# A hybrid attention and expert block on one core: single weight loads at the end, a plain write of the normalised tokens, a later turn of the expert biases

### What is the reference?

```python
x = x + token_mixer(rms_norm(x, g_attn), ...)
h = rms_norm(x, g_ffn)
logits = h @ w_router + b_router             # (256, 32), top 4 of each token, softmax over them
# for each expert e, on the tokens that chose it:
gu = h_e @ w_gu[e] + b_gu[e]                 # w_gu[e]: 1024 x 2048 float32, 8 MB
gate, up = minimum(gu[:, :1024], 7), clip(gu[:, 1024:], -7, 7)
y_e = ((up + 1) * gate * sigmoid(1.702 * gate)) @ w_down[e] + b_down[e]   # 1024 x 1024, 4 MB
x = x + sum over experts of weight_e * y_e
out = rms_norm(x, g_final)
```

### What was edited?

Three places change. The 20 chunks 168 to 187, which ten transfers of 4 MB filled, are loaded by one transfer of 2 MB each, so that the last 24 chunks are loaded without pairs (two of them still in halves); each waits for its own slot. ScalarE writes `hn` in the order of `x`, and the gather reads each tile of 128 columns in steps of four. PE turns the expert biases after the second sum of the logits instead of before it, with four filling products behind it instead of six.

```diff
-    def in_fours(v):
-        return v.rearrange("p (c q k) -> p c k q", c=2, k=4)
-    def in_tiles(v):
-        return v.rearrange("p (c k q) -> p c k q", c=2, k=4)
+    def in_tile(f):
+        return slice(4 * P * (f // 4) + f % 4, 4 * P * (f // 4 + 1), 4)
...
-        for n in range(2 * AHEAD + turns * BODY, NE * PER_E - 4, 2):
-            sp.wait_ge(chunk_done, last_in_slot(n + 1) + 1)
-            load_pair(n)
-        sp.wait_ge(chunk_done, last_in_slot(NE * PER_E - 4) + 1)
-        load_expert(NE * PER_E - 4)
+        for n in range(2 * AHEAD + turns * BODY, NE * PER_E - 3):
+            sp.wait_ge(chunk_done, last_in_slot(n) + 1)
+            load_expert(n)
...
-            nc.scalar.activation(in_tiles(hn[:, t, :]), in_fours(x[:, t, :]), ACT.Copy, scale=tiny[:, 6 + t:7 + t])\
-              .then_inc(xn_ready, 1)
+            nc.scalar.activation(hn[:, t, :], x[:, t, :], ACT.Copy, scale=tiny[:, 6 + t:7 + t]).then_inc(xn_ready, 1)
...
         route(1)
+        add_groups(1)
         pe.wait_ge(bias_here, 16)
         take_bank(pe, "bgT")
...
         filled("bgT", ins)
-        add_groups(1)
         take_bank(pe, "count")
-        stay_busy(bank[2], 6)
+        stay_busy(bank[2], 4)
...
-                    ins = mm(b[:, k * P:k * P + P], hn[:, t, (4 * i + k) * P:(4 * i + k) * P + P], su[:, t, :],
+                    ins = mm(b[:, k * P:k * P + P], hn[:, t, in_tile(4 * i + k)], su[:, t, :],
```

### Where does the old version spend its time?

How to read it: one execution, slowest core, us unless ns; L and a number is a source line. 1 busy time by engine, 2 the same in 40 slices (tenths; PEclk the granted TensorE clock), 3 DMA queues, 4 the chain that set the end, 5 groups by cost and what they waited for, 6 DMA issues and landing times.

```text
span 1103.1 us, 13356 instructions
## 1 busy us (share of the span) xinstructions
PE 1032.2 (94%) x5358; PEld 525.3 (48%) x5358; DVE 274.4 (25%) x533; ACT 265.3 (24%) x508; POOL 47.3 (4%) x96
## 2 busy tenths in 40 slices
PE   8999999999999999999999999898989999989897
PEld 6979997443434343434343434343434333343333
DVE  6477775211111111111111111111111011111113
ACT  5756655411111111111111121011111111111112
POOL 2052210100000000000000000000000000000000
PEclk9999999999999999999999999999999999999999
DMA  9842479999999999999999999999999999999993
GB/s 332 310 167 105 154 260 410 416 421 433 430 433 430 434 430 433 433 430 434 429 434 431 430 435 430 434 429 433 433 430 433 431 435 429 431 434 430 432 424 143
DMA packets 28393, 431.90 MB, mean 392 GB/s; under 512 B 2700, under 2 KB 3783, under 8 KB 14023
## 3 DMA queue, kind: packets, MB, share of 16 engines
q1 hardware_dynamic: 28000, 430.88, 92.3%
q0 software_dynamic: 288, 0.55, 0.3%
q10 hardware_dynamic: 70, 0.02, 0.0%
HBM read 430.39 MB, written 1.05 MB: 391 GB/s over the span
## 4 chain that ended last, share of the span: by engine, by line
PE 68%; DMA 24%; DVE 4%; ACT 2%; issue 1%; another core or an unknown queue 1%; SPq 0%; DVEq 0%; ACTq 0%
PE psum L1429 65%; DMA ring<-in_w_gu 22%; PE psum L1820 2%; DMA ring<-in_w_in 1%; DVE small L1344 1%; DVE small L1334 1%; DVE small L1345 1%; DVE small L1339 1%; ACT small L881 1%; PE psum L1585 0%; DVE small L1341 0%; ACT hn L841 0%; PE psum L1806 0%; ACT w L709 0%
## 5 line engine op out<-in xcount | busy, mean ns | idle before, releaser
L1429 PE MATMUL psum<-ring,x 128*64 128x512 f32 x2048 | 459.4, 602 | 19.1 <-DMA ring<-in_w_gu 18.5
L1429 PEld LDWEIGHTS psum<-ring,x 128*64 128x64 f32 x2048 | 161.2, 139 | 299.7 <-issue 293.3
L1429 PE MATMUL psum<-ring,small 128*64 128x512 f32 (+1 forms) x1056 | 228.3, 585 | 27.7 <-DVE small L1345 26.8
L1334 DVE TENSOR_TENSOR small<-psum,small 128x512 f32<-128x512 f32 x31 | 21.5, 692 | 548.0 <-PE psum L1820 548.0
L1429 PEld LDWEIGHTS psum<-ring,small 128*64 128x64 f32 (+1 forms) x1056 | 78.5, 136 | 165.3 <-issue 160.8
L881 ACT ACTIVATE small<-psum 128x512 f32<-128x512 f32 x62 | 33.6, 594 | 373.3 <-PE psum L1429 373.3
L892 ACT ACTIVATE x<-psum 64x512 f32<-64x512 f32 x62 | 36.6, 591 | 263.2 <-PE psum L1429 262.5
L1429 PE MATMUL psum<-h_hi,w 128*128 128x256 f32 x384 | 78.7, 294 | 1.9 <-DVE w L984 1.1
L1429 PE MATMUL psum<-x,small 128*128 128x512 f32 x136 | 65.3, 605 | 0.0
L1429 PEld LDWEIGHTS psum<-h_hi,w 128*128 128x128 f32 x384 | 61.9, 191 | 3.2 <-issue 1.7
L1429 PE MATMUL psum<-small,hn 128*128 128x128 f32 x512 | 59.9, 275 | 0.4 <-ACT hn L841 0.4
(11 more groups left out here) (249 smaller groups left out, 650.4 us busy)
## 6 DMA issues: line engine op xcount, KB each, us to landing
ring<-in_w_gu SPq DMA_DIRECT2D x55, 4096.0 KB, 45.5
ring<-in_w_down SPq DMA_DIRECT2D x27, 4096.0 KB, 42.7
ring<-in_w_gu SPq DMA_DIRECT2D x17, 2048.0 KB, 13.2
ring<-in_w_down SPq DMA_DIRECT2D x9, 2048.0 KB, 13.0
ring<-in_w_in SPq DMA_DIRECT2D x7, 2048.0 KB, 17.5
ring<-in_w_o SPq DMA_DIRECT2D x2, 2048.0 KB, 7.8
ring<-in_w_fox_out SPq DMA_DIRECT2D x1, 2048.0 KB, 7.8
ring<-in_w_mla_out SPq DMA_DIRECT2D x1, 2048.0 KB, 8.7
```

Of the source, the lines that this page charges most:

```text
L1334: nc.vector.tensor_tensor(gt, turned_view[0], bias(it, u, 0), ALU.add).then_inc(gate_read, 1)
L1429: return nc.tensor.matmul(o, lhsT, rhs, start=start, stop=stop, skip_group_check=True)
```

### What were the times without the change?

| | |
|---|---|
| time, median of 3 runs | 1104.15 us (1104.01 to 1104.91) |
| the profiled execution | 1104.83 us, span of its trace 1103.1 us |
| PE busy | 1032.2 us (94%) |
| DVE, ACT, POOL busy | 274.4, 265.3, 47.3 us |
| moved by the transfers | 431.90 MB, mean 392 GB/s |
| transfers of 4 MB, issue to landing | 55 for `w_gu`, 45.5 us; 27 for `w_down`, 42.7 us |
| transfers of 2 MB of expert weights | 17 for `w_gu`, 13.2 us; 9 for `w_down`, 13.0 us |
| chain of waits | PE 68%, DMA 24%, DVE 4%, ACT 2% |

### What was expected?

The prediction took the expert phase to be bound by the weight stream, not by PE. Its terms -3 (single loads), +1 (their lower rate) and -1 (plain write) gave 1101.0 us, range 1098.5 to 1104.3.

### What happened to the run time?

The kernel now needs 3.0% more time.

The changed kernel took 1136.55 us (median of 4 runs, 1136.52 to 1137.08) against 1104.08 us before in the same comparison: 1.0296 times the time, interval 1.0278 to 1.0314, so 32.5 us slower. The forecast was 1101.0 us.

The account below looks back on a forecast made before the run.

Parts of the forecast that it names:

- The gather's reads in steps of four: Gather of the normalised tokens in the expert phase: reading in steps of four is hidden; no size given.
- The end is the end of the stream plus what PE still has to do: Expert phase: PE catches up with the weight stream, then waits for data; only the loads act at the end.
- the prediction put this near 725 us: Expert phase: PE, 27 us per expert against 29 us for its data, catches up with the stream near 725 us.
- The single loads at the end, -3 us: Last expert weights: first slot arrives 4.8 us sooner, chain about 4 us shorter, one lost again: -3 us.
- +1 us for their lower rate: Last weight loads: 42 MB at 425 instead of 432 GB/s cost 1.6 us, part reaching the end: +1.
- The rival path, 406 GB/s to the end: Tail: single loads stay at 406 GB/s, 42 MB take 6.2 us longer, about 1107 us; slower given 0.10.
- The plain write, half the time and PE 2 us earlier, -1 us: Before the experts: writing two tiles takes half of 4.22 us, PE starts about 2 us sooner: -1 us.
- The later turn of the biases: Before the experts: turning the biases later only fills idle time of PE; no term in the sum.

### Why was the prediction wrong?

**The gather's reads in steps of four: called hidden, and here the prediction failed.** This is the main cause of the loss. In the gather the normalised tokens are the operand that is loaded as weights, and with four bytes taken out of every sixteen a load of 128 columns took 329 ns instead of 192. A gather of 32 loads took PE 7.62 us instead of 3.74. The plain write together with these reads, alone, made the kernel 31.1 us slower (1135.25 against 1104.19 us); all the rest of the change without them took 1102.02 us.

The step failed twice. First, no price was put on it at all, though the trace before has one. The turns of the hidden values load their operand in steps of four (line 1820), the turns of the selection matrix load neighbouring columns (line 1806); durations are min/median/max:

```profile
L1806 PEld LDWEIGHTS psum<-ident,small x32: 137/142/145, 231.2 to 1069.9; 128*128 128x128 f32 x32
...
L1820 PEld LDWEIGHTS psum<-ident,small x256: 195/211/219, 215.7 to 1082.0; 128*128 128x128 f32 x128
```

Same shape, 142 against 211 ns. An estimate by that difference, 69 ns on each of the gathers' 512 loads, would have been 35 us on PE, more than PE had to give; the measured extra is 61.9 us (121.8 against 59.9). Why the step cost 69 ns a load in the turns and 137 in the gather stays open.

Second, the slack was used as if it were endless. What PE had to give in the expert phase was 18.5 us of waits for data and 10.8 us by which the products of `x` with the ring were longer before (459.4 against 448.6 us; five stretches of 32 products at a slower clock behind waits, 8.78 instead of 7.09 us each, are 8.5 of it): 29.3 us in all. From the first expert product to the end lie 15 gathers, 15 x 3.85 = 57.8 us; less 29.3 that makes 28.5, and the traces have 28.0 (930.7 us from 204.6 us on, against 902.7 us from 200.4 us on). The other 4.2 us came before the first expert product, from the first gather and from a slower clock in front of it, as told below. Together 32.2 us, the difference of the spans.

With every gather's products made twice from neighbouring columns, each load at 192 ns and a gather at 7.31 us, the kernel took 1131.33 us: the time goes by what PE has to do, with or without steps.

**"The end is the end of the stream plus what PE still has to do": right before the change, not after it.** From gather to gather, without a wait for weights, two experts took PE 54.1 us before and take 57.8 us after; the stream needs 25.2 MB / 432 GB/s = 58.3 us for them. On average PE is still as fast, but that isn't enough. When the experts start, two of them lie in the ring, and PE must work off this stock before the stream sets the pace. At 4.2 us gained for two experts it had done so near 694 us, where PE's first wait for weights begins (1.49 us, till 695.61 us; the prediction put this near 725 us); at 0.5 us it never does. The stream is held back by full slots, its last data come 43 us before the end instead of 20, and the single loads at the end reach nothing that counts.

**The single loads at the end, -3 us, and +1 us for their lower rate: the mechanism was right, the size in part luck.** The change with only the order of the tokens put back took 1102.02 us, 2.2 us less than before, and its trace has what was foreseen: half the wait, half the work behind each arrival, one new wait of 1.03 us in the last expert, the last down product 3.2 us earlier. Not foreseen was that 1.7 of these 3.2 us are clock. The last wait for weights before, 2.58 us, is followed by a granted clock of 0.66 and 32 products in 8.78 us, the short ones by 16 in 3.65 us. It is not shown that the single loads cause this: with 4 MB transfers and the gather in steps of two, the last wait was 2.63 us and 32 products behind it took 7.09 us. The single loads alone weren't timed; they share these 2.2 us with the turn of the biases, though the first expert product starts only 0.1 us earlier (200.29 against 200.39 us). The rate of the single loads was 426 GB/s from 960 to 1070 us, near the assumed 425, but the 4 MB transfers had run at 429 there and not at 432, which makes 0.7 us for 42 MB instead of 1.6 (an estimate from these rates). The rival path, 406 GB/s to the end, didn't occur.

**The plain write, half the time and PE 2 us earlier, -1 us: half right.** Two tiles took 2.17 us instead of 4.22. But PE could not start 2 us sooner: before the first expert product it had waited for ScalarE only 0.36 and 0.62 us. And the first gather, at 7.55 us instead of 3.84, took more than that back: PE began the experts 2.5 us later with the plain write and the steps alone (202.88 against 200.39 us), and 4.2 us later in the whole change. With the tokens written so that the gather reads in steps of two, the write was 1.5 us shorter, the gather nearly kept its speed and the experts started 1.4 us earlier; the time was 0.9999 (0.9989 to 1.0008) of before. So a gain of 1 us is neither shown nor ruled out.

**The later turn of the biases: called filling of idle time.** In the run with only the tokens' order put back it cost nothing that can be seen. In the changed kernel's trace the granted clock from 190 to 200 us was 0.66, and the eight filling products before the first positions took 2.07 us instead of 1.16; with the same order of instructions and the tokens put back the clock there was 1.00. Why it fell in one and not in the other stays open. The first expert product starts 1.7 us later than with the plain write and the steps alone (204.54 against 202.88 us), and the medians of these two kernels lie 1.3 us apart.

**The sum.** The three terms, -3, +1 and -1, give 1101.15 us from 1104.15; the forecast rounds this to 1101.0.

### What carries over to other kernels?

Before a rearrangement is moved from a write to the reads, look which operand of PE gets the step, multiply the price of one load by all its loads, and take a first price from a line of the same trace that already reads in steps. Here that price was only half of the true one (69 against 137 ns a load), and yet it was enough to show that the slack would be used up. Slack in a streamed kernel is a sum, the waits for data and what they cost in clock, and it is spent once: here 29 us were there and 58 us were asked for. With a stock of data in front of PE, being as fast as the stream isn't enough, as the stock itself is work that remains when the stream ends.

### What did the runs show of the hardware?

- Loading 128 columns of float32 as weights took 192 ns from neighbouring columns, 196 ns in steps of two (8 bytes) and 329 ns in steps of four (16 bytes): the small step was all but free, the one that leaves no two columns in the same 16 bytes was not. The Trainium skill, page "Advanced Engine Details and Errata", section "SBUF Cachelines", says that at least two accesses must fall on a 16-byte line to absorb the latency; the three loads agree with it.
- The loads bound the gather: 32 of them took 7.54 us in steps of four (0.236 us each), back to back, with products of 128 columns that had fitted in 0.117 us each before.
- A slower TensorE clock did not lengthen these loads in the one place where both met. In the changed kernel's first gather the granted clock from 196.8 to 199.0 us was 0.50, the level of 1.2 GHz, and the 11 loads there took 330 ns (median) against 329 ns from 199 us on, at 1.00; that whole gather took 7.55 us, and 7.62 us at full clock.
- ScalarE's time went the same way with its reads. For 1024 columns of float32 it took 2.1 us where it read `x` in steps of four and wrote side by side, 1.37 us where it read pairs of neighbours and skipped two (as two instructions), and 1.14 us in plain order.
- Behind a wait of PE of 2.58 us the granted clock of the stretch from 1045 to 1050 us was 0.66, a mean of time at 2.4 and at 1.2 GHz, and 32 products took 8.78 instead of 7.09 us. Behind a wait of 2.67 us in the same trace, and behind one of 2.63 us in the kernel whose gather reads in steps of two, 32 products took 7.09 us, the pace of 2.4 GHz: a wait of this length was followed by the lower clock in some places and not in others.
